# Middle experts' down weights issued by ScalarE on its own DMA queue

**Trace summary.** The page is one execution under the profiler, slowest core; times in us unless marked ns, Lnnn a source line. Parts: engine busy times, 40 slices in busy tenths (PEclk is TensorE's granted clock), DMA queues, the critical chain, the costliest instruction groups (busy, mean ns, idle before and its releaser), DMA issues.

```text
span 466.7 us, 5830 instructions
## 1 busy us (share of the span) xinstructions
PE 434.6 (93%) x2314; PEld 239.4 (51%) x2314; DVE 193.5 (41%) x430; ACT 77.8 (17%) x212; POOL 23.7 (5%) x46
## 2 busy tenths in 40 slices
PE   9999999999999999999999998999999875966983
PEld 8899885554454555454444674343543420514331
DVE  1683047835975858778831343110201100200113
ACT  1000121523162111110012441010110100101113
POOL 2120000220000010100001210000000000000000
PEclk9999999999999999999999999999999997988999
DMA  8999557607506107969499899999999999999993
GB/s 286 426 422 384 187 179 275 265 0 298 244 0 279 81 1 291 421 256 427 181 390 424 330 367 390 427 435 428 430 429 430 431 430 431 430 428 431 424 414 120
DMA packets 20636, 150.79 MB, mean 323 GB/s; under 512 B 4956, under 2 KB 7421, under 8 KB 11518
## 3 DMA queue, kind: packets, MB, share of 16 engines
q1 hardware_dynamic: 14400, 145.01, 75.2%
q10 hardware_dynamic: 6206, 5.36, 3.5%
HBM read 147.75 MB, written 2.62 MB: 322 GB/s over the span
## 4 chain that ended last, share of the span: by engine, by line
PE 79%; DMA 12%; SPq 5%; ACT 1%; DVE 1%; issue 1%; POOL 0%; DVEq 0%; POOLq 0%
PE bank L802 35%; PE bank L777 29%; DMA ring<-in_moe_gate_up 7%; SPq L546 5%; PE bank L1255 5%; DMA windows_and_qkT<-in_moe_down 4%; PE bank L1237 4%; PE bank L872 3%; PE bank L808 2%; PE bank L830 1%; ACT nsa L1691 1%; ACT cst L1691 0%; DVE hT_and_y L2307 0%; PE bank L1306 0%; DVE nsa L2238 0%
## 5 line engine op out<-in xcount | busy, mean ns | idle before, releaser
L802 PE MATMUL bank<-ring,x_and_queries 128*128 128x512 f32 x156 | 69.8, 593 | 0.0
L777 PE MATMUL bank<-ring,nsa 128*32 128x512 f32 x304 | 39.0, 652 | 8.0 <-DMA ring<-in_moe_gate_up 7.5
L802 PEld LDWEIGHTS bank<-ring,x_and_queries 128*128 128x128 f32 x156 | 29.0, 190 | 33.2 <-issue 33.1
L2247 DVE SCALAR_TENSOR_TENSOR wr<-cst,bank 128x256 f32<-128x256 f32 x8 | 3.4, 420 | 96.8 <-ACT cst L1698 96.8
L802 PE MATMUL bank<-ring,hT_and_y 128*128 128x512 f32 x96 | 43.5, 597 | 0.0
L777 PE MATMUL bank<-hT_and_y,ring 128*128 128x256 f32 x192 | 42.3, 380 | 0.0
L777 PEld LDWEIGHTS bank<-hT_and_y,ring 128*128 128x128 f32 x192 | 36.2, 190 | 5.7 <-DVE hT_and_y L1784 0.6
L1255 PE MATMUL bank<-selection,Tb 128*128 128x128 f32 x256 | 33.5, 283 | 5.9 <-ACT cst L1691 5.8
L1255 PEld LDWEIGHTS bank<-selection,Tb 128*128 128x128 f32 x256 | 30.3, 193 | 15.5 <-issue 15.4
L2238 DVE COPY nsa<-bank 128x512 f32<-128x512 f32 (+1 forms) x20 | 12.5, 625 | 56.4 <-PE bank L1255 30.4
L802 PEld LDWEIGHTS bank<-ring,hT_and_y 128*128 128x128 f32 x96 | 17.6, 190 | 19.9 <-issue 19.7
(11 more groups left out here) (252 smaller groups left out, 548.2 us busy)
## 6 DMA issues: line engine op xcount, KB each, us to landing
ring<-in_moe_gate_up SPq DMA_DIRECT2D x18, 2048.0 KB, 20.9
ring<-in_dense SPq DMA_DIRECT2D x17, 2048.0 KB, 8.7
spare<-in_moe_gate_up SPq DMA_DIRECT2D x4, 2048.0 KB, 28.0
hT_and_y<-in_moe_gate_up SPq DMA_DIRECT2D x4, 2048.0 KB, 31.2
vr_and_gr<-in_moe_gate_up SPq DMA_DIRECT2D x3, 2048.0 KB, 23.2
keys_and_xs<-in_moe_down SPq DMA_DIRECT2D x2, 2048.0 KB, 25.6
nsa<-in_moe_down SPq DMA_DIRECT2D x2, 2048.0 KB, 30.2
x_and_queries<-in_moe_down SPq DMA_DIRECT2D x2, 2048.0 KB, 34.5
```

The lines of the kernel that those rows point to most:

```text
L777: return nc.tensor.matmul(o, l, r, start=s, stop=e)
L802: ins = nc.tensor.matmul(o, l[:, k, :], r[:, k, :], start=first and k == 0, stop=last and k == n - 1, skip_group_check=True)
```

**Old kernel.**

- median of 3 runs: 469.53 us
- profiled execution, its time: 468.56 us
- its span in the profile: 466.7 us
- TensorE busy: 434.6 us (93%)
- ScalarE busy: 77.8 us (17%)
- SyncE's DMA queue (q1): 145.01 MB, 75.2% of 16 engines' span
- ScalarE's DMA queue (q10): 5.36 MB, 3.5%
- mean granted clock of TensorE: 0.983

**Task.**

```python
def expert(acc, inp):
    wg, wu, wd, c = inp                      # 1024x256, 1024x256, 256x1024, one weight per token
    hid = jax.nn.silu(h @ wg) * (h @ wu)
    return acc + (hid @ wd) * c[..., None].astype(h.dtype), None

out, _ = lax.scan(expert, jnp.zeros_like(h), (w_gate, w_up, w_down, jnp.moveaxis(combine, -1, 0)))
```

**Patch.** SyncE no longer issues the down pairs of experts 12 to 27. ScalarE issues each on its own queue, at the end of its part of a batch, after the same wait on O1 of two batches earlier. The gate-up loads, the single load of expert 11 and the last batch's halves stay with SyncE, in their order.

```diff
                 sp.wait_ge(*step_full("body", "O1.c", 0, b - 2))
                 if b == 2:
                     load_dw(NDW + 1)
+                    return
                 if b == NB - 1:
                     for h in range(2):
                         for j in range(BE):
                             dw_half((NB - 1) * BE + j, h)
                     return
-                for e in range(b * BE + (4 if b == 2 else 2), min(b * BE + 6, (NB - 1) * BE), 2):
-                    dw_pair(e)
...
                 if seg == "body":
                     out_of("O0.c", o_sb[:, 0, :])
+                    if isinstance(b, int) and b < NB - 3:
+                        act.wait_ge(*step_full("body", "O1.c", 0, b))
+                        for e in range((b + 2) * BE + (4 if b == 0 else 2), min((b + 2) * BE + 6, (NB - 1) * BE), 2):
+                            i = e % NDW // 2
+                            act.dma_start(down_pairs[i], a["moe_down"][e // 2:e // 2 + 1].rearrange("e p n -> (e p) n")).then_inc(s_dw_pair[i], 16)
```

**Outcome.** New time over old: 1.0067, so slower.

The change makes the kernel slower: 472.26 us against 468.89 us, medians of 10 runs each, 3.4 us apart; the ratio is 1.0067 with a 95% interval of 1.0052 to 1.0083, which makes the loss about 3.1 us (2.4 to 3.9). The span of the profiled execution goes from 466.7 to 470.2 us.

What follows compares the result with a forecast made beforehand. The prediction took the DMA engines to bound the kernel, the last down half landing at 456.2 us; TensorE's 450 plus about 5 gave 455, just beside it. Adding 1.5 us for delay and clock, it forecast 471.0 us, 8 in 10 for 467.8 to 476.0.

Steps and rivals of the forecast that it cites:

- the DMA engines are full and only the order moves: DMA engines late in the run: share 1.00 to 1.01 at 416 to 430 GB/s; no bytes move away, only order changes.
- it stayed, as forecast: End of the chain: the last down half, landing at 456.19 us, should stay unless the engines run dry.
- three pairs would overtake gate-up 23 and bring it at about 408 us: Piece issued at 360.55 us: pairs of 4.9 us each overtake it, up to 14.6 us later, from 393.4 to about 408.
- TensorE would then have to catch up: TensorE from the late piece on: 408 + 2 + 12.5 + 7.6 + 12.5 + 7.6 = 450 us for the last gate-up piece.
- Plus 1.5 us: Whole kernel: some of the delay, and a lower clock after the longer wait (0.85 was seen), will probably show as 1.5 us.
- the half per cent for which I had given the best chance: Kernel time within 0.5% of before: chance 0.46, against 0.12 for faster and 0.42 for slower.
- little slack was left at the end: TensorE near the end: it idles only 1.8 us in 440 to 450 us, so little slack is left.
- two queues might raise the rate: DMA over the last 150 us: rate above 430 GB/s, 2% giving about 3 us and 466.5 us; chance of faster 0.12.

**Why the prediction was right, and where it was too small.**

The gate-up pieces, 2 MB each, are numbered in the order of their use: 20 to 23 are batch 5's, 24 to 27 batch 6's, 28 to 31 the last batch's. A pair is the 2 MB of down weights of two experts and is called by the first of them.

The main cause: pair 26, issued by ScalarE on its own queue, takes its share of the DMA engines ahead of gate-up pieces that SyncE had queued before; it left 25.8 us after gate-up 23 and landed beside it (408.5 and 407.4 us). TensorE waits 5.0 us for gate-up 23, works on at the lower clock, and has no slack left in which to catch up before the end: the kernel took 472.26 us against 468.89. With this one pair put back behind gate-up 27 on SyncE's queue, and the other seven left with ScalarE, the kernel took 468.56 us, as before the change (468.87); with this pair alone moved to ScalarE it took 471.87.

- **That the DMA engines are full and only the order moves** was right. Their share was 1.01 at 428 to 430 GB/s with both queues at work. With the pair moved forward on SyncE's queue, and no second queue, the kernel was slower too (470.53 us), so the queue is the means and the order the cause. The last down half landed at 456.7 us (issued at 438.5, 18.2 on the way), against 456.2 before: it stayed, as forecast, but no longer set the end.
- **That three pairs would overtake gate-up 23 and bring it at about 408 us** was right in the number: it landed at 407.4, against 393.4 before. But only pair 26 overtook it on the way. Pairs 22 and 24 left ahead of it, since gate-up 23 was itself issued 7.2 us later than before, and that I hadn't seen. And most of this delay costs nothing: with pair 26 put back and pairs 22 and 24 still ahead of it, it landed at 403.3, and the time was that of before.
- **That TensorE would then have to catch up, with its last gate-up piece ending at about 450 us** was right in kind; it ended at 452.6 us. I had reckoned 14.5 us from the start of gate-up 23's piece to the next batch's first. It took 16.8 on the chain (407.40 to 424.17). The piece ran 3.64 us in place of 1.90 and the gather behind it 2.65 in place of 2.00, after 5.0 us of idling; the granted clock was 0.50 in the piece, the lower level of 1.2 GHz. I had also left out four small matmuls ahead of the last batch, 1.9 us, and counted each set of four pieces at 7.6 us where it takes 7.0. Behind the last piece I had put 5 us for turning the hidden values and the tokens' weights, and so TensorE 1.2 us ahead of the last down half. It came to the products on the second halves of the down weights at 458.7 us, 6.1 us on (the products on the first halves and their sums stand between), 2.0 us after the last of them had landed.
- **"Plus 1.5 us"** is the term that was mis-sized. The loss was about 3.1 us by the ratio of 1.0067 (the medians are 3.4 us apart, the two spans 3.5), and so it was just clear of the half per cent for which I had given the best chance. I had written that some of the delay and a lower clock would show, and gave no price to either. The price of the clock: with TensorE kept at work through the wait by matmuls whose outcome nobody reads, the data as late as ever, the stretch from the start of gate-up 23's piece to the next batch's first took 14.33 us in place of 16.70, and the ratio to the kernel before was 1.0022 (1.0005 to 1.0038) in place of 1.0067. So about 2 us are the clock, and 1 us is lateness alone; the split is rough, as the intervals of the two ratios leave 1 to 3 us for the clock.
- **That little slack was left at the end** was right, and it is what turns a delay into time. Compare the change with and without its last pair, 26. TensorE begins the last batch at 443.58 us with it and at 437.17 without it, 6.4 us apart: 4.05 from the landing (407.40 against 403.35) and 2.37 from the clock (16.70 against 14.33 us). The spans differ by only 3.3 us, since without the pair TensorE waits for the last gate-up piece, which lands at 447.07 us and sets the end there.
- **That two queues might raise the rate**, the strongest way to a faster kernel, didn't happen: over 300 to 450 us both kernels moved 429 GB/s.

The Trainium skill's page "TensorE: Matmul & The Clock Gate", section "HAM oscillation — how this bites in real kernels", says that waits for a DMA between groups of matmuls let the clock be throttled again, so that the next group starts at half speed. The trace here agrees, with 3.64 us against 1.90 for a piece of the same shape. That such a slow piece can also cost nothing is seen in the trace before the change: there gate-up 23's piece took 3.22 us at 393.48, and the end was set by the last down half's landing.

**What to carry to other kernels.**

Where one queue already fills the DMA engines and feeds an engine in order, ask what a second queue can still change. Here it added no bandwidth (429 GB/s either way); it changed who was served first: a pair issued on it 25.8 us after a piece on the full one landed beside that piece. Ask which transfer is needed next, and how late the last one that is overtaken may come: here seven of eight pairs could go early for nothing, and the eighth, needed last, cost 3 us. And where an engine's wait becomes longer, add what the clock takes behind it, if the chain to the end runs through that engine.

**What I had not expected.**

The low clock was a large part of the loss, about 2 of 3 us, and what it costs depends on which waits fall where. Take two variants of the kernel before with only pair 26 moved: ahead of gate-up 24 on SyncE's own queue, or to ScalarE's queue. Gate-up 27 came equally late in both (its piece began at 427.34 and 427.60 us), but from there to the last batch they needed 14.33 and 15.95 us, and they took 470.53 and 471.87 us. In the first the granted clock behind the piece was 1.00, after a wait of 1.42 us; in the second 0.69, after a wait of 2.94 us. The first had its low clock one piece earlier, on gate-up 26 (3.43 us), ahead of the wait that took it up.

Nor had I expected that one pair could make nearly the same loss by two ways. With pair 26 alone on ScalarE's queue TensorE waited 2.94 us for gate-up 27; after the whole change it waited 5.0 us for gate-up 23 and for no piece behind it. The last batch began at 443.55 and 443.58 us.

Filling the wait for gate-up 23 with work that nobody needs brought back about 2 us of the change's loss. A 128x512 matmul with a 128x128 weight, in float32, is recorded as two, of together 0.9 us; ten of them overran the wait by 2.8 us and the kernel took 474.6 us, five fitted and it took 470.53.
